# Expert results that carry the residual: weights and residual applied per slot, before the scatter

### What is the reference?

```python
top_v, top_i = lax.top_k(e_logits, EXPERT_TOPK)            # 2 experts of the token's group
top_w = jax.nn.softmax(top_v, axis=-1) * p_g
gates = jnp.sum(one_hot(eid, N_EXPERTS) * top_w[..., None], axis=1)
for e in range(N_EXPERTS):
    hid = jax.nn.silu(jnp.dot(h, w_gate[e])) * jnp.dot(h, w_up[e])
    y = y + gates[:, e:e + 1] * jnp.dot(hid, w_down[e])
...
x = x + gate_m[:, None] * y
return rms_norm(x, g_final)
```

### Which lines change?

The normalized row that was gathered for a token's first expert stays in its buffer, and the expert's result is added to it there; the scatter then sends the sum. Rows of the second expert are multiplied by zero first. To do so each slot needs its own expert weight and a flag that says whether it belongs to a first expert. The weights are split into three bfloat16 parts and brought into slot order by TensorE with the one-hot matrices that also make the row lists. Gathers go through four buffers that are also the results' buffers, so a gather waits for the scatter of the chunk four before it. The read-back of the normalized rows goes, and the combine becomes a plain sum of two rows. VectorE computes the weights ahead of the first affine copy, and the load of `out_row` comes behind the new matmuls. (Weights are already scaled by the row's root mean square factor, as before.)

```diff
-        xg = [HF[:, 1024 * i:1024 * (i + 1)] for i in range(2)]
+        held = [HF[:, a:a + 1024] for a in (0, 1024, 4096, 5120)]
-        ysb = [HF[:, 4096 + 1024 * i:5120 + 1024 * i] for i in range(2)]
...
+            gate_up_load(sp, expert_of(6), 6, (0,))
+            sp.wait_ge(sel_ps, 5)
             sp.dma_start(out_row, mod_dram[:, 3 * D:4 * D].partition_broadcast(P).rearrange("p o n -> p (o n)")
                          ).then_inc(out_row_in, 16)
-            gate_up_load(sp, expert_of(6), 6, (0,))
             down_load(sp, expert_of(6), 6)
...
-                    back = {last_use[25]: range(0, 6), last_use[26]: range(6, T)}
-                    if n - 1 in back:
-                        for t in back[n - 1]:
-                            sp.dma_start(XT[:, t, :], h2_dram[P * t:P * (t + 1), :]).then_inc(x2_back, 16)
...
             def gather(n):
-                if n >= 2:
+                if n >= 4:
+                    pool.wait_ge(y_out[n % 2], 16 * (n // 2 - 1))
+                elif n >= 2:
                     pool.wait_ge(t_ps, n - 1)
-                pool.indirect_dma_start(out=xg[n % 2], ...
+                pool.indirect_dma_start(out=held[n % 4], ...
...
             for n in range(NSTEP):
-                if n + 4 < NSTEP:
-                    gather(n + 4)
+                if n >= 1 and n + 3 < NSTEP:
+                    gather(n + 3)
                 scatter(n)
...
-            for i, t in enumerate(mixed):
-                for k in range(2):
-                    act.activation(diag[:, i, k, :], ident[:, :], ACT.Copy, scale=rt[:, 5 + k, t:t + 1]
-                                   ).then_inc(diag_done, 1)
...
+                both = rt[:, 5:7, :]
+                link(dve.tensor_copy(weight_part[0], both))
+                link(dve.tensor_tensor(weight_rest, both, weight_part[0], ALU.subtract))
+                link(dve.tensor_copy(weight_part[1], weight_rest))
+                link(dve.tensor_tensor(weight_part[2], weight_rest, weight_part[1], ALU.subtract))
+
+            def spread_weights(low, tiles, out_):
+                for a in range(3):
+                    end = dve.scalar_tensor_tensor(out=out_[:, :, :, a, :], in0=low, scalar=0.0,
+                                                   in1=weight_part[a].unsqueeze(3).to_broadcast([P, 2, T, tiles]),
+                                                   op0=ALU.is_gt, op1=ALU.mult)
+                    end.then_inc(weights_at, 1)
+
+            def keep_weights(first, ps, tiles):
+                return dve.tensor_reduce(row_weight[:, first:first + tiles], ps.rearrange("p (a n) -> p n a", a=3), AX_X,
+                                         ALU.add)
...
-            def ev_y(e, b, stored):
-                dve.wait_ge(y_out[b], stored * 16)
+            def ev_y(e, buf, weight, is_first, counted):
                 for h in range(2):
                     part = slice(BANK * h, BANK * (h + 1))
                     dve.wait_ge(dn_ps, 2 * e + h + 1)
-                    dve.tensor_tensor(ysb[b][:, part], PS[:, 5 + h, :], out_row[:, part], ALU.mult).then_inc(y_sb, 1)
+                    dve.scalar_tensor_tensor(out=PS[:, 5 + h, :], in0=PS[:, 5 + h, :], scalar=weight, in1=out_row[:, part],
+                                             op0=ALU.mult, op1=ALU.mult).then_inc(hh_done, 1)
+                    dve.wait_ge(hh_done, counted + h + 1)
+                    dve.scalar_tensor_tensor(out=held[buf][:, part], in0=held[buf][:, part], scalar=is_first,
+                                             in1=PS[:, 5 + h, :], op0=ALU.mult, op1=ALU.add).then_inc(y_sb, 1)
...
             dve.wait_ge(modc_set, 1)
+            weigh_experts()
+            link(dve.tensor_scalar(row_first[:, 0:NSTEP], PS[:, 2, NSTEP:2 * NSTEP], float(S) + 0.5, None, ALU.is_lt))
+            spread_weights(low_tok, NSTEP, weight_is)
             ev_t(0, 0)
-            weigh_experts()
-            dve.wait_ge(out_row_in, 32)
-            ev_hid(0, 0)
+            dve.wait_ge(sel_ps, 5)
+            link(keep_weights(0, PS[:, 6, 0:3 * NSTEP], NSTEP))
+            ev_hid(0, 0, 0)
...
             def combine(t):
                 y1, y2 = yg[t]
                 dve.wait_ge(yg_in[t], 32)
-                link(dve.scalar_tensor_tensor(out=XT[:, t, :], in0=y1, scalar=w1[:, t:t + 1], in1=XT[:, t, :],
-                                              op0=ALU.mult, op1=ALU.add))
-                dve.scalar_tensor_tensor(out=XT[:, t, :], in0=y2, scalar=w2[:, t:t + 1], in1=XT[:, t, :],
-                                         op0=ALU.mult, op1=ALU.add).then_inc(cb_done, 1)
+                dve.tensor_tensor(XT[:, t, :], y1, y2, ALU.add).then_inc(cb_done, 1)
...
+            def list_weights(bank, at, tiles, rows, weights):
+                for q in range(T):
+                    for k in range(2):
+                        end = pe.matmul(PS[:, bank, at:at + 3 * tiles], rows[:, k, q, :],
+                                        weights[:, k, q, :, :].rearrange("p a n -> p (a n)"),
+                                        start=(q == 0 and k == 0), stop=(q == T - 1 and k == 1))
+                return end
...
-            turn_rows(0, 0, 16)
+            turn_rows(0, 0, 16, 0)
+            pe.wait_ge(weights_at, 3)
+            list_weights(6, 0, NSTEP, row_is, weight_is).then_inc(sel_ps, 1)
             gate_up(0, 0, *weights_of(0, GUS))
...
-            pe.wait_ge(x2_back, 16 * T)
-            for i, t in enumerate(mixed):
-                if i == 2:
-                    pe.wait_ge(rows_out, 1)
-                add_into(i, ident[:, :], XT[:, t, :], True, False)
-            pe.wait_ge(diag_done, 8)
             for i, t in enumerate(mixed):
                 pe.wait_ge(yg_in[t], 32)
-                add_into(i, diag[:, i, 0, :], yg[t][0], False, False)
-                add_into(i, diag[:, i, 1, :], yg[t][1], False, True).then_inc(mix_ps, 1)
+                add_into(i, ident[:, :], yg[t][0], True, False)
+                add_into(i, ident[:, :], yg[t][1], False, True).then_inc(mix_ps, 1)
```

More of the change, by code:

```diff
@@ L233, in hybrid_layer @@
         idx = sb("idx", [P, 4], I32)
+        ov_scale = sb("ov_scale", [P, 4])
         eid = sb("eid", [P, NE], I32)
@@ L363, in hybrid_layer @@
         yg_in = [sem(f"yg_in{i}") for i in range(T)]
-        cb_done, fin_sq, fin_done, fin_out, diag_done, mix_ps = (
-            sem(n) for n in ("cb_done", "fin_sq", "fin_done", "fin_out", "diag_done", "mix_ps"))
+        cb_done, fin_sq, fin_done, fin_out, mix_ps = (
+            sem(n) for n in ("cb_done", "fin_sq", "fin_done", "fin_out", "mix_ps"))
         gu_at = [QKV[:, 0:4096], QKV[:, 6144:10240], QKV[:, 20480:24576], W7[:, :], X[:, 0:4096],
@@ L383, in hybrid_layer @@
         mixed = (0, 2, 4, 6)
-        diag = SC[:, 0:1024].rearrange("p (i k n) -> p i k n", i=4, k=2)
+        logit_room = logits[:, :, :].rearrange("p t n -> p (t n)")
+        row_weight, row_first = logit_room[:, 0:NT], logit_room[:, NT:2 * NT]
+        weight_part = [logit_room[:, 2 * NT + T * a:2 * NT + T * (a + 1)].bitcast(BF16).rearrange("p (k t) -> p k t", k=2)
+                       for a in range(3)]
+        weight_rest = logit_room[:, 2 * NT + 3 * T:2 * NT + 5 * T].rearrange("p (k t) -> p k t", k=2)
         yg = [[QKV[:, D * (2 * i + k):D * (2 * i + k + 1)] for k in range(2)] for i in range(T)]
@@ L408, in hybrid_layer @@
         ov_reached, ov_tile, ov_low = HF[:, 3120:3616], HF[:, 3616:3856].bitcast(BF16), by_slot(HF[:, 3856:4096], NOV)
+        weight_is = R[:, 160:160 + 24 * NSTEP].bitcast(BF16).rearrange("p (k t a n) -> p k t a n", k=2, t=T, a=3)
+        ov_weight_is = HF[:, 3120:3120 + 24 * NOV].bitcast(BF16).rearrange("p (k t a n) -> p k t a n", k=2, t=T, a=3)
         ov_high, ov_row_is = by_slot(HF[:, 6144:6624], 2 * NOV), by_slot(HF[:, 6656:7680], P)
@@ L429, in hybrid_layer @@
         passed, tables_set = sem("passed"), sem("tables_set")
-        x2_back = sem("x2_back")
+        weights_at = sem("weights_at")
         def over(b):
@@ L708, in gather @@
             def gather(n):
-                if n >= 2:
+                if n >= 4:
+                    pool.wait_ge(y_out[n % 2], 16 * (n // 2 - 1))
+                elif n >= 2:
                     pool.wait_ge(t_ps, n - 1)
-                pool.indirect_dma_start(out=xg[n % 2], out_offset=None, in_=h2_dram,
+                pool.indirect_dma_start(out=held[n % 4], out_offset=None, in_=h2_dram,
                                         in_offset=bass.IndirectOffsetOnAxis(ap=lst[:, n:n + 1].bitcast(U32), axis=0),
@@ L719, in scatter @@
                 pool.indirect_dma_start(out=y_dram, out_offset=bass.IndirectOffsetOnAxis(
-                                            ap=dst_rows[:, n:n + 1].bitcast(U32), axis=0), in_=ysb[n % 2], in_offset=None,
+                                            ap=dst_rows[:, n:n + 1].bitcast(U32), axis=0), in_=held[n % 4], in_offset=None,
                                         bounds_check=2 * S - 1, oob_is_err=False).then_inc(y_out[n % 2], 16)
```

(53 more changed lines are left out.)

### What does the profiler show before the change?

One profiled execution on the slowest core, in us unless ns is written; L12 is line 12 of the kernel. 1 busy time (PEld: TensorE's weight loads), 2 busy tenths in 40 slices (PEclk: granted clock), 3 DMA queues, 4 the chain that ended last, 5 costly groups with the idle time before them and its releaser, 6 DMA issues.

```text
span 1006.0 us, 15057 instructions
## 1 busy us (share of the span) xinstructions
PE 953.2 (95%) x5352; PEld 520.0 (52%) x5352; DVE 594.4 (59%) x1597; ACT 400.9 (40%) x909; POOL 119.5 (12%) x219
## 2 busy tenths in 40 slices
PE   3899999999999999999999999999899999998984
PEld 2465576444447856677766555556533433333421
DVE  3388647999999799987777333456422222232217
ACT  6131135666660388877668221212211111121113
POOL 3001000000007510110000000000111111111004
PEclk9899999999999999999999999998999999998999
DMA  9997100110102000040000411089799999999979
GB/s 325 334 358 277 43 22 21 43 41 22 42 23 47 1 1 1 2 169 22 1 2 2 167 45 40 23 352 382 307 409 422 421 419 421 420 420 421 418 296 367
DMA packets 70381, 189.88 MB, mean 189 GB/s; under 512 B 10200, under 2 KB 37136, under 8 KB 58016
## 3 DMA queue, kind: packets, MB, share of 16 engines
q1 hardware_dynamic: 62176, 170.53, 44.2%
q0 software_dynamic: 5760, 16.78, 4.3%
q10 hardware_dynamic: 2368, 1.57, 0.6%
HBM read 174.17 MB, written 18.89 MB: 192 GB/s over the span
## 4 chain that ended last, share of the span: by engine, by line
PE 65%; DVE 20%; DMA 6%; issue 4%; SPq 2%; ACT 1%; POOL 1%; POOLq 0%; DVEq 0%; ACTq 0%
PE PS L2031 12%; PE PS L1908 11%; DVE BIAS L1168 8%; PE PS L2054 6%; PE PS L1801 6%; PE PS L1844 5%; PE PS L1866 4%; DMA X<-in_w_down_dram 3%; PE PS L1762 3%; PE PS L1714 3%; PE PS L1861 2%; DVE X L1232 2%; PE PS L1739 2%; PE PS L1679 2%; PE PS L2018 2%
## 5 line engine op out<-in xcount | busy, mean ns | idle before, releaser
L1714 PE MATMUL PS<-HT,X 128*128 128x512 f32 x384 | 168.8, 593 | 0.0
L1714 PEld LDWEIGHTS PS<-HT,X 128*128 128x128 f32 x384 | 72.5, 190 | 92.4 <-issue 92.4
L878 ACT ACTIVATE X<-X,nmx 128x128 f32<-128x128 f32 (+7 forms) x128 | 98.4, 770 | 51.5 <-DVE nmx L1232 51.0
L2031 PE MATMUL PS<-QKV,HT 128*32 128x512 f32 (+2 forms) x560 | 113.0, 594 | 2.4 <-ACT HT L976 1.7
L1908 PE MATMUL PS<-QKV,HT 128*128 128x512 f32 x256 | 113.7, 597 | 0.0
L1168 DVE TENSOR_SCALAR_CACHE_REDUCE BIAS<-SC,W 128x384 f32<-128x384 f32 (+3 forms) x128 | 96.4, 809 | 1.1
L1526 DVE TENSOR_TENSOR HT<-PS,HT 128x256 f32<-128x256 f32 x20 | 8.5, 425 | 140.9 <-ACT HT L984 140.9
L861 ACT ACTIVATE X<-SC,W 128x896 f32<-128x896 f32 x64 | 69.6, 1088 | 43.0 <-DVE W L1156 43.0
L1801 PE MATMUL PS<-QKV 64*128 64x512 f32 (+3 forms) x384 | 79.0, 517 | 1.6 <-DVE nmx L1232 1.1
L1908 PEld LDWEIGHTS PS<-QKV,HT 128*128 128x128 f32 x256 | 47.4, 190 | 53.7 <-issue 53.6
L1844 PE MATMUL PS<-ident,X 128*128 128x128 f32 x432 | 63.2, 279 | 2.1 <-DVE X L1250 2.0
(11 more groups left out here) (306 smaller groups left out, 1544.9 us busy)
## 6 DMA issues: line engine op xcount, KB each, us to landing
QKV<-in_w_down_dram SPq DMA_DIRECT2D x20, 1024.0 KB, 24.5
QKV<-in_w_gate_dram SPq DMA_DIRECT2D x19, 1024.0 KB, 17.3
QKV<-in_w_up_dram SPq DMA_DIRECT2D x19, 1024.0 KB, 20.4
QKV<-in_w_ada_dram SPq DMA_DIRECT2D x8, 2048.0 KB, 12.5
QKV<-in_w_ada_dram SPq DMA_DIRECT2D x8, 1024.0 KB, 12.4
X<-in_w_in_dram SPq DMA_DIRECT2D x16, 512.0 KB, 3.8
X<-in_w_down_dram SPq DMA_DIRECT2D x8, 1024.0 KB, 22.3
QKV<-expert_rows SPq DMA_DIRECT2D x16, 512.0 KB, 10.3
```

What stands on the lines that cost most here:

```text
L878: act.activation(sc, sc, ACT.Exp, bias=nmx[:, i % 4, m:m + 1], scale=-1.0, accum_out=rs[:, i, m:m + 1]).then_inc(exp_done, 1)
L1714: end = pe.matmul(PS[:, 2 * b + half, :], WS[:, b, j, :], HT[:, j, BANK * half:BANK * (half + 1)], start=(j == 0), stop=(j == KC - 1))
L2031: end = pe.matmul(PS[at, 2 + b, :], hgT[b][:, P * c_ + at.start:P * c_ + at.stop], WGU[w][:, c_, :, :], start=(c_ == 0), stop=(c_ == KC - 1))
```

### How long did it take before?

| | |
|---|---|
| median of 3 runs | 1008.46 us (1006.54 to 1008.69) |
| the profiled execution's own time | 1007.81 us |
| span of the profile | 1006.0 us |
| TensorE (PE) busy | 953.2 us, 95% of the span |
| VectorE (DVE) busy | 594.4 us, 59% |
| GpSimd (POOL) busy | 119.5 us, 12% |
| granted TensorE clock, mean | 0.987 of full speed |
| expert phase | from about 711 us to 966 us |
| combine and final norm | from about 971 us to the end |

### Faster or slower?

New time over old: 1.0124, so slower.

The changed kernel took 1020.5 us (median of 4 runs, 1019.84 to 1020.8) beside 1008.23 us (median of 4 runs) before: a ratio of 1.0124, 95% interval 1.0106 to 1.0141. It is 12.3 us slower. A ratio is taken over all runs and can differ a little from that of the medians.

The account below looks back on a forecast made before the run. The prediction took TensorE's steps of about 12.1 us and full transfers as joint limits of the expert phase. Terms of +0.7, -0.4, -1.2 and +3.5 us summed to +2.6 us, giving 1011 us, range 1005 to 1022.

Parts of the forecast that it names:

- The arithmetic for the weights by slot: Ahead of the first affine copy, where VectorE sat idle for 5.62 us: the added weight arithmetic counted as free.
- The second eviction operation: Each half of a chunk's eviction gets two operations instead of one; only the last chunk shows it: +0.7 us.
- Dropping the read-back of the normalized rows: The residual's read-back starts behind the last weights; dropping it frees transfers nothing waits for, with no gain counted.
- The tail: One 1.28 us operation goes per odd tile, but the last even tile is paced by its rows' arrival: -0.4 us.
- The late weight load: Expert phase, a load 30.68 us in flight, landing at 920.11 us; one gather less ahead of it: -1.2 us.
- The gathers in the loop: Each gather waits for the scatter four chunks before; 17.6 us or more needed against 17.2, last gather exposed: +3.5 us.
- TensorE's 6 us to spare before 920 us: Expert phase ahead of the late load: some 6 us of TensorE slack, mostly absorbing earlier stalls; none behind it.
- The way to the other side: Scatters land faster than gathers, no gather late, load's 1.2 us and relieved tail remain: 1006 us; chance of faster 0.18.
- TensorE may start the combine cold: At the combine, without residual matmuls before it, TensorE may start cold, as when 32 matmuls took 6.47 us; no separate size.

### Why the prediction found the direction and mis-sized the loop

The cause of the loss is the gather's wait for an earlier scatter's landing. A gather, the scatter that goes out behind it and the hand-over to the next gather then follow each other in a cycle of 13.2 us, where TensorE's step is 11.9: 12.4 us (median) from the gather's issue to the scatter's landing, and some 0.8 us until the next gather goes out. Put alone into the kernel before, the wait gave a ratio of 1.0100, against 1.0124 for the whole change. With a fifth buffer and the scatter ahead of the gather, and all the rest of the change kept, the ratio was 0.9974: the way the gathers wait cost about 1.5%, 15 us, and what remains is 0.3% (0.1 to 0.5) faster than the kernel before. No run separates the share of the fifth buffer and of the new order in these figures.

The direction and the mechanism, a scatter and a gather in series, were forecast, and the wide range of 1005 to 1022 us held 1020.5. The size was not: +2.6 us were forecast and 12.3 measured.

- **The arithmetic for the weights by slot, moved ahead of the first affine copy, costs nothing: held.** VectorE's idle time ahead of the first affine copy fell from 5.62 to 0.23 us, and gate and up began 1.55 us after ScalarE's copy, 1.56 before the change.
- **The second eviction operation shows once, at the last chunk, +0.7 us: held.** Two operations take 0.77 + 0.76 us where one took 0.70. Leaving one out of the changed kernel moved its time by nothing that could be measured (1018.61 us, ratio 1.0124, 1.0082 to 1.0165).
- **Dropping the read-back of the normalized rows frees transfers that nothing waits for: held.** The DMA engines' share fell to 0.19 in 958 to 980 us, where in the kernel before the 22 us ahead of the last scatter's issue had 0.92, and no step got shorter.
- **The tail, -0.4 us, because the last even tile is paced by its rows' arrival: held.** From the last scatter's issue to the end it took 38.2 us, and 38.7 before. TensorE began the last even tile 25.2 us after that issue (980.49 to 1005.67 us), and 25.3 before (967.28 to 992.62).
- **The late weight load, -1.2 us with one gather less ahead of it: not seen in the changed kernel**, because TensorE arrived later than the load. With five buffers and the scatter first it showed again: the load landed at 915.7 us, 206.6 us after the first gather's issue, where before it was 209.0 us, so 2.4 us sooner. It left 2.1 us of waiting where there had been 3.9, and the down projection behind it took 3.6 us instead of 6.5, so it was worth more than 1.2.
- **The gathers in the loop, a scatter and a gather in a row, +3.5 us: the term that was mis-sized.** The mechanism was right, and so were both transfers: a median of 8.9 us for a scatter and 8.6 for a gather, against 8.8 each. But 17.6 us against 17.2 made a gather late by 0.4 us only, and TensorE's 6 us to spare before 920 us were to absorb most of that. The very lap that was sized, from scatter 0 to the transposes of chunk 4, took 19.75 us (741.18 to 760.93): the first scatter took 10.3 us, and 0.8 us of hand-over between its landing and the gather had been left out. A later one took 18.5 (769.72 to 788.26). Above all, one late gather was counted where TensorE waited for eleven. That the transfers "also queue behind each other" had no number. It is the 13.2 us cycle, 1.26 us above a step (11.92 us, against about 12.1 in the prediction), in fifteen intervals. TensorE waited 15.0 us for rows, 12.8 of them before 920 us, more than the 6 us to spare. Three down projections, after waits of 1.9 to 3.0 us, also ran slower, 5.14 to 5.30 us instead of 3.4 to 3.6; the granted clock's mean was 0.94 and 0.93 in those stretches of 25 us, and 1.00 elsewhere in the loop. The late load's wait and the slow projection behind it, 3.9 + 2.8 us in the kernel before, went. With the second eviction's 0.8 us that is 15.0 + 4.9 - 6.7 + 0.8 = 14.0 us of the 15.7 by which the phase grew; the other 1.7 us were not traced.
- **The way to the other side, 1006 us with no gather late: it needed another kernel.** With five buffers and the scatter first no gather was late, and the kernel took 1004.87 us.
- **TensorE may start the combine cold: it did.** In the changed kernel the clock granted in 980 to 990 us, while TensorE waited for the first rows of the combine, was 0.51 of full speed (the level of 1.2 GHz), and the first two tiles' 16 matmuls took 8.99 us, where two tiles at full speed take 7.4. It lay off the path. The chain went through the last even tile, 3.71 us, after its rows had landed.

The last scatter, on quiet queues, took 3.31 us before the change. The Trainium skill ("DMA: Bandwidth & Descriptors", section "Anatomy of one DMA — SWDGE (gpsimd) path") puts a transfer issued by GpSimd at about 2.0 us plus its bytes over 436 GB/s, which for 512 KB is an estimate of 3.2 us; the trace agrees. Under a full weight stream the medians were 8.6 us for a gather and 8.9 for a scatter of the same size. The same page of the Trainium skill (section "SWDGE vs HWDGE vs iDMA") says that each DMA engine takes turns between its queues. The traces fit that: in the changed kernel the shortest gather, issued at 825.54 us, took 4.1 us, while the DMA engines were at 0.53 (825 to 830 us); in most of the phase they were full. No run isolated it.

### What carries over to other kernels?

When a buffer is kept from its gather to its scatter, its reuse waits for a landing, and that landing has to be counted with the hand-over and with everything that the issuing engine's program holds behind the wait. Compare the interval between transfers with the step, not one transfer's slack with its length: here a cycle 1.3 us too long cost that in every step, and a fifth buffer alone only delayed the bill (1012.04 us). Issue what is ready first, and the transfer that may wait after it: with the fifth buffer and that order the kernel took 1004.87 us.

### What was not expected of the hardware?

- Handing a scatter to the queue 0.8 us earlier, with one eviction operation left out, let it land no earlier. Its median grew from 8.9 to 9.9 us, while it followed the gather ahead of it more closely (2.5 us behind instead of 3.3, medians from 740 to 900 us).
- A gather issued 1.3 us behind a scatter took 11.3 us (median, 740 to 900 us, the kernel with five buffers and the scatter first), against 8.6 us (median) in the changed kernel, where a gather went out only when the scatter ahead of it had landed. A scatter issued 1.3 us behind a gather took 10.4 to 12.3 us in the kernel with five buffers and the gather first. So two such transfers in flight took longer each, but the pair took 12.1 us in the one and 12.5 in the other (medians), less than the two in a row, 17.5 us.
- Short waits of TensorE were followed by a slower projection in some steps and not in others. After waits for rows of 3.00, 1.98 and 1.90 us in the changed kernel the down projection took 5.14, 5.30 and 5.15 us; after one of 1.55 us it took 3.62.
